# T2 of the down projection: GpSimd subtraction in SBUF in place of accumulating transfers

## The diff under test

In the six passes of down, T2's tile k is computed by GpSimd as B22's tile k less T1's tile k, after the low part of product 7's item k. B22 is still whole then, and T1 is in block 11. ScalarE's rounding for product 6 waits for the tile's own count, and the load of the next block 11 waits for the last T2 tile as well. The 11 steps of gate and up keep the transfers.

```diff
+T2_FIRST = CHUNKS
...
+def made(j, k):
+
+    return sum(depth(i) for i in range(T2_FIRST, j)) + k + 1
...
                 sp.wait_ge(ring_lo_ready, after(j, 5))
+                if j >= T2_FIRST:
+                    sp.wait_ge(t2_made, made(j, depth(j) - 1))
                 load_block(j + 1, 11)
...
-                for h in range(2):
-                    pool.wait_ge(ring_lo_ready, item_of(j, 7, min((h + 1) * HK // 2, depth(j)) - 1) + 1)
-                    for into, src in block_pieces(j, 11, h, 12):
-                        pool.dma_start(into, src, accum_op=ADD).then_inc(t2_added[h], 16)
+                if j < T2_FIRST:
+                    for h in range(2):
+                        pool.wait_ge(ring_lo_ready, item_of(j, 7, (h + 1) * HK // 2 - 1) + 1)
+                        for into, src in block_pieces(j, 11, h, 12):
+                            pool.dma_start(into, src, accum_op=ADD).then_inc(t2_added[h], 16)
+                else:
+                    for k in range(depth(j)):
+                        pool.wait_ge(ring_lo_ready, item_of(j, 7, k) + 1)
+                        cols = slice(k * P, (k + 1) * P)
+                        nc.gpsimd.tensor_tensor(blocks(j)[12][:, :, cols], blocks(j)[22][:, :, cols],
+                                                blocks(j)[11][:, :, cols], SUB).then_inc(t2_made, 1)
...
+                elif product == 6 and j >= T2_FIRST:
+                    act.wait_ge(t2_made, made(j, k))
                 elif product == 6:
                     act.wait_ge(t2_added[2 * k // HK], 16 * block_dmas(j, 11, 2 * k // HK))
```

More of the change, by code:

```diff
@@ L457, in build_layer @@
         rows_before = {11: 48, 12: 48, 22: 32, 21: 32}
-        sums_ready, t2_added = sem("sums_ready"), [sem(f"t2_added{h}") for h in range(2)]
+        sums_ready, t2_made, t2_added = sem("sums_ready"), sem("t2_made"), [sem(f"t2_added{h}") for h in range(2)]
         ring_hi_ready, ring_lo_ready, item_done = (
```

## What the kernel has to compute

```python
FFN_HIDDEN = 5632
h = rms_norm(x, norm_ffn[l])
x = x + (jax.nn.silu(h @ ffn_gate[l]) * (h @ ffn_up[l])) @ ffn_down[l]
return rms_norm(x, norm_final)
```

## The kernel as it stood

| | |
|---|---|
| time, median of 3 runs | 2756.17 us (2754.2 to 2756.76) |
| the profiled execution: its own time, its span | 2760.97 us, 2759.2 us |
| TensorE matmul, busy | 2709.7 us (98%) |
| VectorE, busy | 1832.2 us (66%) |
| ScalarE, busy | 1233.6 us (45%) |
| GpSimd, busy | 792.6 us (29%) |
| 2480 to 2550 us, in down: TensorE, VectorE, ScalarE, GpSimd busy | 70.00, 61.57, 42.20, 8.52 of 70 us |
| granted TensorE clock, mean | 0.995 |

### Profiler output for the unedited kernel

The page is one execution under the profiler, slowest core; times in us unless marked ns, Lnnn a source line. Parts: engine busy times, 40 slices in busy tenths (PEclk is TensorE's granted clock), DMA queues, the critical chain, the costliest instruction groups (busy, mean ns, idle before and its releaser), DMA issues.

```text
span 2759.2 us, 38078 instructions
## 1 busy us (share of the span) xinstructions
PE 2709.7 (98%) x14050; PEld 2182.2 (79%) x14050; DVE 1832.2 (66%) x3007; ACT 1233.6 (45%) x2050; POOL 792.6 (29%) x751
## 2 busy tenths in 40 slices
PE   8999999999999999999999999999999999999998
PEld 7767777777777777888887888888888877888876
DVE  5657364363563654422268888888888889888886
ACT  5444343343333433322335555555455456555555
POOL 2324234233342342554440221122222222111112
PEclk9999999999999999999999999999999999999999
DMA  5222122222222223433435576667766678887783
GB/s 190 77 77 103 67 85 87 82 75 95 72 88 73 76 95 115 158 150 127 150 135 169 149 181 173 169 169 187 170 155 150 174 182 244 208 249 177 199 217 107
DMA packets 328920, 386.77 MB, mean 140 GB/s; under 512 B 142640, under 2 KB 229168, under 8 KB 315824
## 3 DMA queue, kind: packets, MB, share of 16 engines
q1 hardware_dynamic: 281808, 315.33, 35.4%
q0 software_dynamic: 38176, 53.76, 11.3%
q10 hardware_dynamic: 8768, 15.47, 1.6%
HBM read 333.10 MB, written 55.57 MB: 141 GB/s over the span
## 4 chain that ended last, share of the span: by engine, by line
PE 88%; DVE 6%; ACT 2%; issue 2%; DMA 1%; DVEq 1%; POOL 0%; SPq 0%; ACTq 0%; POOLq 0%
PE dense L2084 12%; PE dense L2086 11%; PE dense L2085 11%; PE work L2462 11%; PE work L2466 11%; PE work L2464 11%; PE dense L2462 3%; PE dense L2466 3%; PE dense L2464 3%; DVE ring_lo L1777 1%; PE work L2252 1%; DVEq L1330 1%; DMA tight<-w_down 1%; PE work L2304 1%; ACT whi L857 1%
## 5 line engine op out<-in xcount | busy, mean ns | idle before, releaser
L786 POOL TENSOR_TENSOR wlo<-raw,whi 128x512 fp32r<-128x512 f32 x400 | 541.5, 1384 | 891.1 <-ACT whi L857 891.1
L857 ACT ACTIVATE ring_hi<-wblock 128x512 fp32r<-128x512 f32 x840 | 527.8, 632 | 513.7 <-PE work L2466 337.0
L1777 DVE TENSOR_TENSOR ring_lo<-wblock,ring_hi 128x512 fp32r<-128x512 f32 x840 | 571.8, 686 | 121.7 <-ACT ring_hi L857 115.2
L2462 PE MATMUL work<-ring_hi,S_hi 128*128 128x512 f32 x1460 | 572.4, 392 | 10.9 <-DVE ring_lo L1777 10.8
L2464 PE MATMUL work<-ring_hi,S_lo 128*128 128x512 f32 x1460 | 569.1, 390 | 0.0
L2466 PE MATMUL work<-ring_lo,S_hi 128*128 128x512 f32 x1460 | 568.9, 390 | 0.0
L2084 PE MATMUL dense<-H_hi,whi 128*128 128x512 f32 x1208 | 505.3, 418 | 10.0 <-DVE H_lo L1358 8.5
L2086 PE MATMUL dense<-H_hi,wlo 128*128 128x512 f32 x1208 | 473.4, 392 | 0.0
L2085 PE MATMUL dense<-H_lo,whi 128*128 128x512 f32 x1208 | 473.3, 392 | 0.0
L857 ACT ACTIVATE whi<-raw 128x2048 fp32r<-128x2048 f32 (+1 forms) x109 | 198.2, 1821 | 469.7 <-PE dense L2086 386.7
L2462 PEld LDWEIGHTS work<-ring_hi,S_hi 128*128 128x128 f32 x1460 | 274.4, 188 | 79.2 <-DVE ring_lo L1777 14.8
(11 more groups left out here) (333 smaller groups left out, 3517.7 us busy)
## 6 DMA issues: line engine op xcount, KB each, us to landing
raw<-w_slots SPq DMA_DIRECT2D x101, 1024.0 KB, 4.8
wblock<-w_gu SPq DMA_DIRECT2D x88, 1024.0 KB, 9.0
wblock<-w_down SPq DMA_DIRECT2D x60, 512.0 KB, 6.7
wblock<-w_gu POOLq DMA_DIRECT2D x22, 1024.0 KB, 10.0
S_raw<-s_dram SPq DMA_DIRECT2D x14, 1024.0 KB, 8.5
tight<-w_down SPq DMA_DIRECT2D x20, 512.0 KB, 8.7
gates_dram<-gout ACTq DMA_DIRECT2D x32, 256.0 KB, 2.1
gin<-gates_dram SPq DMA_DIRECT2D x16, 512.0 KB, 3.6
```

Of the source, the lines that this page charges most:

```text
L786: done = nc.gpsimd.tensor_tensor(wlo[s][:, at], raw[s][:, at], whi[s][:, at].bitcast(f32), SUB)
L857: return A.activation(dst, src, ACT.Copy, scale=scale)
L1777: V.tensor_tensor(ring_lo[w % RING][:], of_tile(j, source[product], k), ring_hi[w % RING][:].bitcast(f32), SUB).then_inc(ring_lo_ready, 1)
L2462: PE.matmul(banks[a][:], S_hi[product][:, k, tok], high[:], start=(k == 0 and product not in (3, 2)), stop=False, skip_group_check=True)
```

## On the chip

The edit cost 0.96% of the run time.

The kernel takes 2783.14 us (median of 4 runs, 2780.96 to 2785.59) in place of 2756.47 us; the ratio is 1.0096, 95% interval 1.0084 to 1.0108. It is slower by 27 us. The profiled execution after has a span of 2782.4 us, only 23 us more than before (2759.2 us), because the execution profiled before was itself 4.5 us above the median.

A forecast was written before the change was run, and what follows sets the result against it. The prediction took TensorE to set down's pace at 1.36 us an item, VectorE close behind. It reckoned 24 us lost less 3 us gained, some 21 us lost, so 2777 us, range 2756 to 2796.

The forecast's parts named there:

- The direction, slower: Whole kernel: slower by over 0.2%, chance 0.81; within 0.2% had 0.14, faster by over 0.2% had 0.05.
- the step named: In product 7 of down, each T2 tile on GpSimd shuts VectorE out for most of the tile's 1.3 us.
- An item of product 7 of about 2.4 us: In down, an item of product 7 was to take some 2.4 us in place of 1.36.
- A loss of 4.5 us in a pass of eight and 3 us in one of six: Cost of GpSimd's subtractions in down's passes: 4 x 4.5 + 2 x 3 = 24 us.
- the ring of four buffers: TensorE's ring of four items in down; with product 5 it was to take up 3 or 4 of 8 us.
- the lighter product 5: Product 5 in down; with the ring of four items it was to take up 3 or 4 of 8 us.
- A gain of about 3 us from the transfers: In down, removing the accumulating transfers was to save about 3 us; only the two six-pair passes wait for them.
- the bound: Upper limit of the gain: TensorE's waits for low parts in the whole of down, 5.6 us.
- The other side: In down, GpSimd's tiles fall into VectorE's gaps waiting for ScalarE, TensorE's ring covers the rest: 2753 us; no separate chance.

## Looking back

### Why the prediction was right: VectorE waits for GpSimd's reads in the product where it has no time

The main cause is shown. T2's subtraction on GpSimd and VectorE's subtractions with both inputs in SBUF exclude one another. In product 7 VectorE makes for each item (one tile of the product) a low part and, for most, a tile of T3. A T2 tile holds one of these operations up for 1.1 us, so such an item takes 2.31 us where TensorE needs 1.36, and TensorE waits. With T2 made by nobody in down the kernel took 2751.5 us; with the subtraction on GpSimd 2783.1 us; so 32 us of cost stand against 5 us that the removal of the transfers gives, and the kernel got 27 us slower.

- The direction, slower, with 0.81 on it: right, and by the step named, that a T2 tile on GpSimd shuts VectorE out for most of its length. This was read from the kernel before, where one subtraction of VectorE took 1.25 us beside GpSimd and 0.69 us alone. The 0.57 us by which that subtraction was said to outlast GpSimd's first tile take the shortest of these tiles (1.26 us); with a quarter of the four tiles' 5.50 us they are 0.46 us, which changes nothing in the reading. A rule of the Trainium skill bears on it, on the page "SBUF — State Buffer", section "Who interferes with whom": an instruction of VectorE with two SBUF inputs contends with one of GpSimd that reads SBUF, not with one that only writes it, and one with at most one SBUF input, outside the performance modes that use two ports, doesn't contend. This case's traces agree on each point: the low part took 1.79 us beside the subtraction and 1.09 us beside a copy, T3 took 0.69 us beside GpSimd filling the tile with a constant, and a transpose took 0.71 us beside the subtraction.
- An item of product 7 of about 2.4 us: 2.31 measured. VectorE's own part of it was put at about 1.3 us; without T2 its two operations take 1.20 us.
- A loss of 4.5 us in a pass of eight and 3 us in one of six, 24 us in all: too small. Against a kernel in which nobody makes T2 in down, and measured between the stores of `c22buf` that each pass makes late in product 2, the changed kernel loses 8.0 us in the first pass, 5.6, 5.3 and 5.4 us in the next three, 4.1 us in the fifth and 3.6 us in the last, 32 us in all. The prediction counted all eight items at full length, 8 us, and took off 3 or 4 us for the ring of four buffers, through which VectorE can be ahead of TensorE, and the lighter product 5. The runs show another count: T3 is made beside six items only, or four in a pass of six, TensorE waited for just these, and 0.95 us for each gives 5.7 and 3.8 us. The last two T2 tiles of a pass cost TensorE nothing visible, and no lead of the ring is to be seen: in the second pass TensorE waited from the first low part that T2 held up. The first pass is the worst: VectorE has the last work of gate and up to do there as well, and in two places it was an operation of that work (`c22buf`, two inputs in SBUF) that took 1.78 us in place of 0.75.
- A gain of about 3 us from the transfers: too small as well, 5.4 us. The two waits for T2 (1.5 and 1.3 us of TensorE) were counted, though the prediction named all of TensorE's waits for low parts, 5.6 us, as the bound. What was not counted: in the second pass ScalarE had also waited 4.2 us for a load of down's other operand (`S_raw`), and TensorE 1.4 us behind it, and neither that wait nor one of 3.2 us more for the same tensor is there without the transfers. Between the stores named above, the kernel before was longer than the one without T2 by 1.7 us in the second pass, 3.5 us in the fifth and 1.6 us in the sixth, and differed by at most 0.2 us in the others. Why the fifth gives more than its wait, and whether the transfers shared the transfer engines' time with the load of `S_raw`, was not tested.
- The two errors, 8 us of cost and 2 us of gain, partly cancel: 2777 us forecast, 2783 measured. That the number is so close owes something to luck; the mechanism doesn't.
- The other side, that T2 falls into VectorE's gaps (2753 us), fell: in product 7 VectorE's operations stand 0.60 us apart and fill 1.20 of 1.36 us, so an item leaves 0.16 us, and a T2 tile takes 1.30.

What is left open: a fill as long as the subtraction was not tried, so GpSimd's writes are shown to be harmless for 0.55 us a tile only.

### What to carry to other kernels

Work moved to an idle GpSimd is not free when it reads SBUF while VectorE works on two SBUF operands: here 1.3 us of GpSimd cost VectorE 1.1 us, more than the 0.78 us that VectorE needs, drain included, to do the tile itself. Before moving it, look at the stretch in which it will run, not at the average: VectorE was busy 66% of the span, but in product 7 it had only 0.16 us of each 1.36 left. Down's transfers that add in place took 9.1 us in the median to land, yet all of them cost the kernel only 5 us: T2 is not needed before product 5 is done, and only the two short passes waited for it.

### What the runs showed of the hardware that was not expected

A GpSimd subtraction or copy that reads SBUF and a VectorE subtraction with both inputs there exclude one another for nearly the full length of an operation, and in both directions. A T2 tile that starts 0.17 us into a T3 waits and takes 1.66 us in place of 1.30; the low part behind it then takes 1.79 us in place of 0.69 and ends 0.56 us after T2. So the pair settles into a fixed alternation of 2.30 us, in which both engines count as busy for most of the time, though they work almost in turn: 1.30 us of GpSimd's operation and VectorE's two, 1.20 us without T2, are 2.50 us. A copy that reads one input does the same at its own length (0.62 us alone, 1.02 us here). A busy time that grows at the same instruction count, 1832.2 to 1874.2 us on VectorE, was the sign of it here.
